# Sliding-window attention in another order on three engines, with probabilities scaled on VectorE

**Profiler page.** One profiled execution on the slowest core, in us unless ns is written; L12 is line 12 of the kernel. 1 busy time (PEld: TensorE's weight loads), 2 busy tenths in 40 slices (PEclk: granted clock), 3 DMA queues, 4 the chain that ended last, 5 costly groups with the idle time before them and its releaser, 6 DMA issues.

```text
span 611.0 us, 7092 instructions
## 1 busy us (share of the span) xinstructions
PE 538.6 (88%) x2715; PEld 361.2 (59%) x2715; DVE 285.9 (47%) x500; ACT 198.9 (33%) x349; POOL 42.4 (7%) x47
## 2 busy tenths in 40 slices
PE   3989999999999959999999949959596999999980
PEld 3879789797778757445333438846366545433430
DVE  4845658566555683112221185864356312212127
ACT  4445344454443442121110013476633221110010
POOL 0000000000000000510000430000000060000001
PEclk9999999999999988999999978977796999999997
DMA  8996544454525662899999999620230399999911
GB/s 308 417 416 257 181 158 145 149 196 155 186 73 207 219 237 99 338 424 399 405 422 421 421 240 340 275 70 1 73 134 1 138 365 426 386 418 420 421 41 69
DMA packets 22929, 153.51 MB, mean 251 GB/s; under 512 B 3120, under 2 KB 3568, under 8 KB 4848
## 3 DMA queue, kind: packets, MB, share of 16 engines
q1 hardware_dynamic: 21232, 146.14, 63.4%
q0 software_dynamic: 576, 4.19, 1.7%
q10 hardware_dynamic: 1088, 2.72, 1.2%
HBM read 152.00 MB, written 1.05 MB: 250 GB/s over the span
## 4 chain that ended last, share of the span: by engine, by line
PE 80%; DVE 10%; ACT 5%; issue 4%; DMA 1%; POOL 0%; POOLq 0%; DVEq 0%; SPq 0%; ACTq 0%
PE ps L657 18%; PE ps L515 14%; PE ps L679 9%; PE ps L496 7%; PE ps L721 6%; PE ps L804 5%; PE ps L691 5%; PE ps L581 4%; PE ps L596 2%; PE ps L892 1%; ACT swa_work L1181 1%; ACT swa_work L1172 1%; DVE ret_parts L1250 1%; PE ps L867 1%; DMA z<-in_x_cols 1%
## 5 line engine op out<-in xcount | busy, mean ns | idle before, releaser
L1250 DVE TENSOR_TENSOR ret_parts<-ring_low,ret_parts 128x1024 fp32r<-128x1024 f32 x64 | 78.1, 1224 | 71.5 <-ACT ret_parts L1003 71.3
L657 PE MATMUL ps<-ring_low,moe_work 128*64 128x512 f32 x400 | 100.2, 594 | 3.8 <-issue 1.9
L1003 ACT ACTIVATE ret_parts<-ring_low 128x1024 fp32r<-128x1024 f32 x64 | 67.9, 1062 | 103.1 <-PE ps L515 60.9
L515 PE MATMUL ps<-ret_parts 128*128 128x512 f32 x384 | 90.0, 393 | 1.7 <-issue 1.7
L515 PEld LDWEIGHTS ps<-ret_parts 128*128 128x128 f32 x384 | 71.7, 188 | 17.9 <-issue 3.1
L657 PEld LDWEIGHTS ps<-ring_low,moe_work 128*64 128x64 f32 x400 | 32.0, 137 | 57.0 <-issue 53.8
L1124 ACT ACTIVATE moe_parts<-ps 128x512 fp32r<-128x512 f32 x32 | 17.4, 595 | 137.4 <-PE ps L679 137.4
L1585 DVE TENSOR_TENSOR moe_parts<-ps,moe_parts 128x512 fp32r<-128x512 f32 x32 | 20.6, 685 | 86.7 <-ACT moe_parts L1124 86.7
L496 PE MATMUL ps<-ret_parts 128*128 128x256 f32 x384 | 49.2, 291 | 11.5 <-DVE ret_parts L1250 11.5
L496 PEld LDWEIGHTS ps<-ret_parts 128*128 128x128 f32 x384 | 48.4, 199 | 11.7 <-DVE ret_parts L1250 11.7
L679 PE MATMUL ps<-ring_low,moe_work 128*64 128x512 f32 x176 | 43.8, 598 | 1.8 <-DVE moe_work L1577 1.8
(11 more groups left out here) (192 smaller groups left out, 584.9 us busy)
## 6 DMA issues: line engine op xcount, KB each, us to landing
ring_low<-in_w_moe_in SPq DMA_DIRECT2D x50, 1024.0 KB, 8.4
ring_low<-in_w_ret_in SPq DMA_DIRECT2D x23, 1024.0 KB, 9.5
ring_low<-in_w_moe_out SPq DMA_DIRECT2D x22, 1024.0 KB, 10.3
ring_high<-in_w_moe_in SPq DMA_DIRECT2D x14, 1024.0 KB, 8.9
ring_high<-in_w_moe_out SPq DMA_DIRECT2D x10, 1024.0 KB, 8.0
ring_low<-in_w_ret_out SPq DMA_DIRECT2D x8, 1024.0 KB, 4.9
ln_rows<-in_ln_rows POOLq DMA_DIRECT2D x4, 1024.0 KB, 9.7
ring_low<-in_w_swa_in SPq DMA_DIRECT2D x3, 1024.0 KB, 16.0
```

What stands on the lines that cost most here:

```text
L515: last = mm(ps[:, (2 * j + t) % 3, :], xT_parts[:, a, 2 * i + k, t * P:(t + 1) * P], w[:, b, k, :], start=(i == 0 and k == 0 and n == 0), ...
L657: last = mm(ps[e * SLOTS:(e + 1) * SLOTS, 4 + i % 2, :], xsT[:, half * KT // 2 + k, (2 * i + e) * SLOTS:(2 * i + e + 1) * SLOTS], w[e][:, ...
L1003: af(w_parts[:, p % SPLIT_BUFS, 0, :], ring_low[:, u % RET_RING, p % 2 * PIECE:(p % 2 + 1) * PIECE], ACT.Copy).then_inc(w_high, 1)
L1250: tt(w_parts[:, b, 1, :], ring_low[:, u % RET_RING, p % 2 * PIECE:(p % 2 + 1) * PIECE], w_parts[:, b, 0, :].bitcast(F32), ALU.subtract).th ...
```

**Old kernel.**

| | before |
|---|---|
| median of 3 runs | 613.02 us (612.09 to 613.04) |
| the profiled execution's own time | 612.86 us |
| its span in the profile | 611.0 us |
| PE, DVE, ACT, POOL busy in the span | 538.6, 285.9, 198.9, 42.4 us |
| mean granted TensorE clock | 0.945 of full speed |
| share of the chain that ended last | PE 80%, DVE 10%, ACT 5%, issue 4% |

**Reference program.**

```python
def swa_mixer(x, positions, w_in, b_in, sinks, w_out):
    proj = x @ w_in + b_in
    q, k, v = jnp.split(proj, [SWA_Q_WIDTH, SWA_Q_WIDTH + SWA_KV_WIDTH], axis=-1)
    q = rope(q.reshape(B, S, SWA_HEADS, SWA_HEAD_DIM), positions)
    k = rope(k.reshape(B, S, SWA_KV_HEADS, SWA_HEAD_DIM), positions)
    ...                        # kb, vb: own and previous chunk of 64 keys
    s = jnp.einsum('bnlgrd,bnmgd->bgrnlm', qc, kb) * (SWA_HEAD_DIM ** -0.5)
    s = jnp.where(valid[:, None, :], s, MASK_VALUE)
    p = jax.nn.softmax(jnp.concatenate([s, sink], axis=-1), axis=-1)[..., :-1]
    o = jnp.einsum('bgrnlm,bnmgd->bnlgrd', p.astype(x.dtype), vb)
    return o.reshape(B, S, SWA_Q_WIDTH) @ w_out

x = layer_norm(DEEPNORM_ALPHA * x + mix, ln_gain[i, 0], ln_bias[i, 0])
```

**Change tried.**

- TensorE's order: the projection of token tile 0 goes ahead of tile 1 in pairs of pieces; group 0's keys and queries are transposed and scored before the pieces 6 to 9 are all projected; the second group's scores, values and the output steps are interleaved anew. ScalarE and VectorE follow in a matching order.
- The scaling of the probabilities goes from ScalarE (eight instructions a block) to VectorE (one or two a block), behind the reciprocal.
- Probabilities are transposed into the banks of their own block's scores; all blocks' values share bank 4; waits change accordingly. One of VectorE's small steps in the row maxima is folded into another with negated sinks.
- The output tail (both layers) takes the last three pieces of token tile 0 piece by piece over both column halves, where before it took half by half.
- An exponential of one column is done on ScalarE ahead of the attention.

```diff
-SCORE_BANK = (0, 2, 6, 4)
-PROBS_BANK = (4, 4, 6, 4)
-VALUE_BANK = (2, 3, 6, 7)
+SCORE_BANK = (2, 0, 2, 6)
+VALUE_BANK = 4
...
             def output_tail(L, parts, pieces):
...
-                for t in range(TT):
+                def product(t, n, k):
+                    w = pieces(k)
+                    for i, (a, b) in enumerate(SPLIT_PRODUCTS):
+                        last = mm(ps[:, 2 * t + n, :], parts[:, a, k, t * P:(t + 1) * P],
+                                  w[:, b, 0, n * BANK:(n + 1) * BANK],
+                                  start=False, stop=(k == end - 1 and i == 2))
+                    return last
+
+                for k in range(end - SPLIT_BUFS, end):
                     for n in range(2):
-                        if (t, n) == (1, 1):
-                            transpose_z(L, 0)
-                        for k in range(end - SPLIT_BUFS, end):
-                            w = pieces(k)
...
-                        last.then_inc(mix_done, 1)
+                        last = product(0, n, k)
+                        if k == end - 1:
+                            last.then_inc(mix_done, 1)
+                for n in range(2):
+                    if n == 1:
+                        transpose_z(L, 0)
+                    for k in range(end - SPLIT_BUFS, end):
+                        last = product(1, n, k)
+                    last.then_inc(mix_done, 1)
...
                 def scores(u):
...
-                    if u == 3:
-                        pe.wait_ge(probsT_ready, 4)
+                    if u == 2:
+                        pe.wait_ge(probsT_ready, 2)
...
                 def transpose_probs(u):
 
                     pe.wait_ge(probs_ready, u + 1)
-                    if u == 0:
-                        pe.wait_ge(sqk_ready, 7)
-                    elif u == 1:
-                        pe.wait_ge(probsT_ready, 2)
-                    else:
-                        pe.wait_ge(exp_done, u + 1)
...
                 def values(u):
 
                     pe.wait_ge(probsT_ready, 2 * u + 2)
-                    if u == 0:
-                        pe.wait_ge(exp_done, 2)
+                    if u:
+                        pe.wait_ge(oT_ready, u)
...
                 def output(k, t):
 
                     pe.wait_ge(oT_ready, 2 * (k // 4) + t + 1)
+                    if k == 0:
+                        pe.wait_ge(probsT_ready, 4 + 2 * t)
...
-                transpose_x(0, 0)
-                transpose_x(0, 1)
-                project(0, 0)
-                transpose_x(1, 0)
+                for t in range(TT):
+                    for half in range(2):
+                        transpose_x(t, half)
+                        if (t, half) == (1, 0):
+                            project(0, 0)
                 project(1, 0)
-                transpose_x(1, 1)
-                project(2, 0)
-                for p in range(3):
-                    project(p, 1)
-                for p in range(3, SWA_IN_PIECES):
-                    if p == 8:
-                        transpose_k()
-                        transpose_q(0, 0)
-                    if p == 9:
-                        transpose_q(0, 1)
+                project(0, 1)
+                project(1, 1)
+                for pieces in ((2, 3), (4, 5)):
                     for t in range(TT):
-                        project(p, t)
+                        for p in pieces:
+                            project(p, t)
+                transpose_k()
+                transpose_q(0, 0)
+                project(6, 0)
                 scores(0)
+                transpose_q(0, 1)
+                project(6, 1)
                 scores(1)
+                for p in (7, 8, 9):
+                    project(p, 0)
+                transpose_probs(0)
+                project(7, 1)
                 transpose_q(1, 0)
-                transpose_q(1, 1)
-                transpose_probs(0)
+                project(8, 1)
+                project(9, 1)
                 scores(2)
                 values(0)
                 transpose_probs(1)
+                transpose_q(1, 1)
+                scores(3)
                 output(0, 0)
                 values(1)
-                scores(3)
                 output(1, 0)
+                transpose_probs(2)
                 output(2, 0)
+                values(2)
                 output(0, 1)
+                transpose_probs(3)
                 output(1, 1)
-                transpose_probs(2)
+                values(3)
                 output(2, 1)
-                values(2)
-                transpose_probs(3)
                 output(3, 0)
                 output(3, 1)
-                values(3)
                 output(4, 0)
                 output(4, 1)
                 output_tail(1, oT_parts, lambda k: piece(SWA_IN_PIECES + k, 1))
...
+            af(silu_first[:, :], minus_half[:, :], ACT.Exp)
...
-            def normalise(u):
-
-                act.wait_ge(s_den, u + 1)
-                for b, width in widths(u):
-                    part = probs[:, u % 2, b, 0:width]
-                    last = af(part, part, ACT.Copy, scale=s_rden[:, u % 2, b:b + 1])
-                last.then_inc(probs_ready, 1)
...
-            for p in range(FIRST_BY_POOL, 11):
+            for p in range(FIRST_BY_POOL, 9):
                 swa_split_high(p)
             copy_kT()
             copy_qT(0)
+            copy_qT(1)
+            swa_split_high(9)
+            exponentials(0)
+            exponentials(1)
+            copy_probsT(0)
+            swa_split_high(10)
+            copy_qT(2)
             swa_split_high(11)
-            copy_qT(1)
             swa_split_high(12)
-            exponentials(0)
-            copy_qT(2)
-            normalise(0)
-            copy_qT(3)
-            copy_probsT(0)
-            exponentials(1)
-            normalise(1)
             oT_high_part(0)
             copy_probsT(1)
+            copy_qT(3)
+            exponentials(2)
+            exponentials(3)
             oT_high_part(1)
...
-            def denominators(u):
+            def normalise_probs(u):
 
                 dve.wait_ge(exp_done, u + 1)
-                if u >= 2:
-                    dve.wait_ge(probs_ready, u - 1)
-                den = s_rden[:, u % 2, :]
-                then(tt(den, s_sum[:, u % 2, :], s_esink[:, u % 2, :], ALU.add))
-                nc.vector.reciprocal(den, den).then_inc(s_den, 1)
+                then(tt(s_rden[:, :], s_sum[:, u % 2, :], s_esink[:, u % 2, :], ALU.add))
+                then(nc.vector.reciprocal(s_rden[:, :], s_rden[:, :]))
+                for first, end, width in ((0, 8, P),) if u % 2 else ((0, 4, CHUNK), (4, 8, P)):
+                    part = probs[:, u % 2, first:end, 0:width]
+                    last = tt(part, part, s_rden[:, first:end].unsqueeze(2).to_broadcast([P, end - first, width]),
+                              ALU.mult)
+                last.then_inc(probs_ready, 1)
...
+            rotate_heads(0)
             swa_split_low(3)
-            rotate_heads(0)
-            swa_split_low(4)
             rotate_heads(1)
-            for p in (5, 6, 7):
+            for p in (4, 5, 6):
                 swa_split_low(p)
             rotate_heads(2)
-            swa_split_low(8)
             rotate_heads(3)
+            for p in (7, 8):
+                swa_split_low(p)
+            row_max(0)
             swa_split_low(9)
+            row_max(1)
+            normalise_probs(0)
+            rotate_heads(4)
+            copy_probsT(0)
             swa_split_low(10)
-            rotate_heads(4)
-            row_max(0)
-            swa_split_low(11)
-            rotate_heads(5, lambda: denominators(0))
-            row_max(1)
-            copy_probsT(0)
-            denominators(1)
-            swa_split_low(12)
-            oT_low_part(0)
+            normalise_probs(1)
+            rotate_heads(5)
             row_max(2)
             copy_probsT(1)
+            oT_low_part(0)
+            row_max(3)
+            swa_split_low(11)
+            normalise_probs(2)
+            swa_split_low(12)
             oT_low_part(1)
...
```

More of the change, by code:

```diff
@@ L159, in build @@
         s_sum = sb("s_sum", [P, 2, 8])
-        s_rden = sb("s_rden", [P, 2, 8])
+        s_rden = sb("s_rden", [P, 8])
+        neg_sinks = sb("neg_sinks", [P, 8])
         logits = sb("logits", [P, TT, NR])
@@ L316, in build @@
         sproj_done = sem("sproj_done")
-        s_den = sem("s_den")
         rot_done = sem("rot_done")
@@ L588, in output_tail @@
                 end = (HR * DV // P, HPG)[L]
-                for t in range(TT):
-                    for n in range(2):
-                        if (t, n) == (1, 1):
-                            transpose_z(L, 0)
-                        for k in range(end - SPLIT_BUFS, end):
-                            w = pieces(k)
[L595 to L598, removed]
-                        last.then_inc(mix_done, 1)
+                def product(t, n, k):
[6 more added lines that the diff above has]
```

(101 more changed lines are left out.)

**Effect.** New time over old: 0.9617, so faster.

The changed kernel took 588.78 us (median of 4 runs, 587.79 to 589.74) against 612.75 us before (median of 4 runs, one more than in the table above): ratio 0.9617, 95% interval 0.9593 to 0.964, so 24.0 us less. The profiled execution took 588.83 us, its span is 587.0 us.

The account below looks back on a forecast made before the run. Badly fed TensorE was taken to bound the attention, with VectorE the next limit. Idle time 10 us, clock 4 us and tails 1.5 us summed to 15.5 us less: 597.5 us, range 592 to 604 us.

Parts of the forecast that it names:

- the eight that the forecast counted: Projection steps of pieces 6 to 9 moved behind the first scores: some 11 us of ready TensorE work covering two softmaxes.
- 10 of 14.9 us of idle time: From last projection to last output products, TensorE idles 14.9 us of 50 us; 10 us expected gone.
- the next limit: VectorE in the attention: about 6 us of scalings and denominators beside 23.2 us of work, about 50 us almost fully shared.
- 4 of at most 8.4 us: Lower TensorE clock, last projection to last output products: costs at most 8.4 us, denser work regains 4 us.
- a new burden on the path: Probability scalings moved from ScalarE to VectorE: four, at 0.7 to 1.2 us each, about 6 us with the denominators.
- the tails 1.5 us: Output tail in each layer: the new order hides its 1.1 us wait, partly counted already, so 1.5 us gained.
- The two long waits named in the forecast: TensorE's waits behind VectorE: 4.6 us for rotated queries, 6.8 us for the third block's transposed probabilities.
- the way to the slower side: In the attention, VectorE's strict order, bank waits, low clock and scaling eat everything: 615 us; chance of slower 0.03.
- The mixtures: The mixtures of experts behind the attention were to shift along unchanged, with no gain or loss of their own.

**Why the forecast had the direction right and the size too small.**

The forecast was 15.5 us less, to 597.5 us in a range from 592 to 604 us; the kernel became 24.0 us faster, 588.8 us, below that range.

**The main cause.** Before the change TensorE had finished every projection before the first scores, so it had nothing to do during the softmax. The change lays projection steps over it: seven, not the eight that the forecast counted, since one still stands ahead of the first scores. With that undone in the changed kernel (all projections ahead of the first scores again, and VectorE's order matched to it) the time was 600.9 us, 12.1 us of the 24.0 us back: TensorE waited 4.6 us for the first scaled probabilities, and its clock over the attention fell from 0.97 to 0.87. This order is the largest single part of the gain, and the forecast named it.

It is not the whole of it. The longest wait of the kernel before, 6.8 us for the values of the third block, did not come back in that run. A third of it, 2.3 us, came back when the scaling alone was put back on ScalarE, and moving the scaling alone in the old order left 5.3 us of it. So most of it seems to have gone by the new order of the second group's scores, values and output steps, or by the moved banks, and no run undoes either by itself: that part is argued, not shown.

**The step that failed: how much of the idle time would go.** The forecast let 10 of 14.9 us of idle time go, because VectorE, with the scalings added, would fill its time almost fully and become the next limit. In the attention as a whole 14.2 of 16.0 us went. VectorE was indeed busy 42.8 of 52.5 us from the key transposes on, but TensorE waited for it only 0.8 us there in all. A busy engine is not yet a limit: its steps stood in an order in which nearly each was done before TensorE came to need it. The forecast's own numbers did not give the limit either: 23.2 us of VectorE's work and 6 us more are 29 of 50 us, and the rotations and splits that move into the stretch were not counted; over the whole kernel VectorE's work grew by 3.7 us. So it deducted a third of the idle time for a limit that it had neither added up nor set against the moments of TensorE's needs.

**The second size that was off: the clock.** The forecast gave back 4 of at most 8.4 us. TensorE's busy time for the same products fell by 8.6 us (78.5 to 69.9), since from the key transposes on the granted clock is 1.00. These are not two independent terms. With the kernel before left as it was and 50 unused products put into its waits, the time fell by 5.5 us, the clock of the stretch rose from 0.76 to 0.93, and the kernel's own products took 6.9 us less. So idle time costs twice, once as waiting and once as half speed behind it. Where nearly all idle time goes, nearly all of the second price goes too; half of it was a discount without a ground. The Trainium skill (TensorE: Matmul & The Clock Gate, section "What's actually happening") describes the same: the throttled level is the default, and activity releases it. The traces agree: the clock is 0.50 behind the 4.6 us wait of the kernel before, and 1.00 from the key transposes to the end of the attention after the change.

**The scaling on VectorE.** The forecast counted it as a new burden on the path. It was a relief. With the scaling back on ScalarE in the new order the time was 596.4 us, 7.6 us more. Moved alone, in the old order, it gave only 2.7 us (609.6 us), as it then lengthened a rotation that TensorE waited for (5.7 us instead of 4.6). So it pays mainly in the new order, where the scalings on ScalarE and the copies behind them held TensorE up for 4.6 us in all (1.0 us for ScalarE with the scaling on VectorE). Eight scalings of a full block took 2.45 us on ScalarE, one takes 1.23 us on VectorE. The Trainium skill (Perfetto Trace Analysis, section "Optimizing Scalar/DVE Operations") says that each ScalarE and VectorE instruction has an access overhead of its own, and that grouping into larger ones can improve throughput where the engine is saturated. The trace agrees on the overhead: VectorE's scalings took 0.43, 0.68 and 1.23 us for 256, 512 and 1024 columns, which leaves an estimated 0.15 us that does not grow with the size. How much of the 2.45 us is due to the number of instructions, and how much to the engine, no run separates.

**The tails.** The forecast gave the tails 1.5 us. With both put back the time was 592.5 us, 3.8 us more; the traces show 1.4 us at each tail, where twelve products instead of six stand ahead of the last split piece. In the first layer this lead is gone again at the start of the attention: the first projection product starts at 364.3 us in both kernels, because it now stands behind transposes that wait for VectorE. Putting it ahead of them gave nothing (589.1 us): it starts 1.3 us earlier, but at half clock, and the lead is 0.17 us by the key transposes. So the later start in itself cost the changed kernel no more than that.

**What held.** The two long waits named in the forecast went, and the way to the slower side, banks and strict orders that hold each other up, did not appear: the longest wait of TensorE from the key transposes to the end of the output is 0.7 us. The mixtures did not quite shift along unchanged: the stretch behind the attention became 1.2 us shorter, which was not traced to a cause.

**What stays open.** Undone one at a time, the three parts cost 12.1, 7.6 and 3.8 us, 23.5 us in all against 24.0 us together. That they nearly add up is in part chance, since the scaling is worth 7.6 us in the new order and 2.7 us in the old one. What the moved banks and the second group's order are worth by themselves was not measured. Nor was the exponential of one column ahead of the attention, which brings forward the 1.28 us in which ScalarE loads its table. In the kernel before that load ended at 399.62 us and the first block's maxima were ready only at 400.2 us, so it held nothing up there; in the new order, where ScalarE goes from a split straight to the first exponentials at 390.37 us, it could have.

**What to carry to other kernels.**

When one engine has a long chain of dependent steps on other engines to wait for, look for its own ready work on the far side of the chain and lay it over; then check each other engine's order against the moment when its result is needed, not its busy share. Price TensorE's idle time with the slow clock behind it: here 14.2 us of idle time brought another 8.6 us of busy time with them. A start that is earlier but lies in time at the low clock may be worth little: of 1.3 us, 0.17 us was left here 20 us later.

**What the runs showed of the hardware.**

Windows of the kernel before, behind its 4.6 us wait:

```profile
404.40:410.00 5.60, 4.51 (x26) 3.69 (x28) 2.38 (x7) 3.53 (x15) 0.00 (x0) 0.50 0.21 86
410.00:416.00 6.00, 3.66 (x19) 1.82 (x16) 2.02 (x4) 4.94 (x22) 0.00 (x0) 0.50 0.00 0
416.00:418.00 2.00, 2.00 (x8) 1.74 (x7) 1.90 (x7) 0.60 (x1) 0.00 (x0) 0.50 0.00 0
418.00:420.00 2.00, 2.00 (x8) 1.03 (x8) 0.27 (x1) 0.00 (x0) 0.00 (x0) 0.50 0.04 8
420.00:430.00 10.00, 10.00 (x62) 7.72 (x58) 2.73 (x8) 8.20 (x43) 0.00 (x0) 0.95 0.00 0
```

One wait of 4.6 us was followed by some 16 us at a granted clock of 0.50, the 1.2 GHz level of the two (1.2 and 2.4 GHz), with smaller waits among them; then, with TensorE busy without a gap from 416 us on, the clock came back. The cost of such a stretch is easily taken for a small part of the wait. Products which nobody reads can make a kernel faster: 50 of them, 5.5 us. And starting TensorE's work 1.33 us earlier brought the full clock no earlier: it was 0.92 at 368.5 to 369.0 us in the changed kernel and 0.50 at the same time in the run that started earlier.
